# The latents' first-half split rows kept in the feed-forward block's tile, and the first-half rows of the latents and of the query latents made during the gate

## The chip, the cores and the metric

The kernel runs on one core of one Trainium2 chip. The metric is the device time of one execution in microseconds (us). Work on the core is spread over engines that each run their own list of instructions in order and meet only through semaphores: TensorE (PE) multiplies matrices, VectorE (DVE), ScalarE (ACT) and GpSimd (POOL) work on elements, and SyncE (SP) issues transfers.

## The reference

One inference step of a two-layer decoder with a width of 1024, for 512 prompt tokens and 64 sample tokens that share the weights. Layer 0 is a convolution mixer, a feed-forward block and a gated embedding; layer 1 is a latent attention mixer, a feed-forward block and a gated embedding. The change sits where layer 0 ends and layer 1 begins:

```python
        x = x + jax.nn.sigmoid(x @ W['ple_gate'][i]) * (ple[i] @ W['ple_proj'][i])   # end of layer 0
...
def shared_kv(x, pos, kv_in_g, w_dkv, kv_norm_g):
    h = rms_norm(x, kv_in_g)
    ckr = h @ w_dkv
    c_kv = rms_norm(ckr[..., :KV_LORA], kv_norm_g)
    k_rope = rope(ckr[..., KV_LORA:], pos)
...
    h = rms_norm(x, W['norm_mix_pre'][i])
    cq = rms_norm(h @ w_dq, q_norm_g)
```

So three products follow each other: the gate's (1024 x 1024), the shared latents' (1024 x 576) and the query latents' (1024 x 768). Both of the latter read the x that the gate has just updated, scaled by two different gains.

## The kernel before

**Layout.** Activations lie with channels on partitions: `X` holds x as 8 row tiles (m = 0 to 7) of 128 channels by 576 tokens, and the tokens are worked on in two halves, h = 0 and h = 1, of 288. Every float32 product is made of three matmuls of rounded operands: a number is split into a high part (ScalarE, a copy or a scaled copy, `split`, L779 and L781) and the rest (VectorE, `lo`, L1653 and L1657). Rows of activations so split live in `AH` and `AL`, 8 row tiles of 576 tokens; `BH` and `BL`, half as large, hold those of the feed-forward block's inner products and later those of the latents. Weights come by transfer to `RAW`, ScalarE writes their high part to `WH` (L729) and GpSimd the rest to `WL` (L1411, L1413).

**Products.** `product` on TensorE takes units in the order of `TILES`. A unit is one tile of 128 output channels by one half of the tokens: 8 row tiles times 3 matmuls (L2406, L2407, L2408) into one of four banks. A unit waits for its weights, for its bank to be emptied (a unit four later uses the same bank), and the first unit of each half waits row by row for `a_lo`, the count of finished low parts. The other engines empty a bank: for the gate VectorE multiplies by the embedding (L2057), for the latents and query latents it copies (L1706).

**The gate** (`gate0`) has 16 units: first half m 0 to 3, second half m 0 to 3, first half m 4 to 7, second half m 4 to 7. For each, ScalarE takes a sigmoid (L1153), VectorE multiplies (L2057) and adds to `X` (L2060). All of the first half of `X` is done after unit 11.

**The latents** (`dkv`) have 10 units: four of the first half, four of the second, then one of each for the rope channels. Their rows are called `kv`. **The query latents** (`dq`) have 12: two of the first half, two of the second, four, four. Their rows are called `mx`. Both sets of rows are written to `AH` and `AL`, at the same place, so `kv` waits until the gate's products of that half have been read (`read_before`), and `mx` until the latents' have.

**Order written out by hand.** On ScalarE and VectorE the first half's `kv` rows stand two by two behind the gate's units 12 to 15, then come the second half's eight `kv` rows. Next ScalarE squares `X` for the mean (16 tiles, added up on GpSimd, L1435 and L1438), takes two roots and squares the latents. Behind that stand the 16 high parts of `mx`. On VectorE the copies of the latents' units follow the `kv` rows, and the `mx` rows of the first half stand before the copy of the last latent unit. The order in which rows are counted is `SPLITS`.

Of the kernel before, what the change touches and what calls it, by code (L numbers as in the profile page):

```python
# [26 lines left out]
F32 = mybir.dt.float32  # L27
# [6 lines left out]
P = 128  # L34
# [163 lines left out]
for _c in range(NCH):  # L198
# [16 lines left out]
    [(v, h, n) for v, n in (("g0", KT), ("kv", KT), ("mx", KT), ("cq", QL // P), ("o", NH), ("ff1", KT), ("g1", KT))  # L215
     for h in range(2)]
# [42 lines left out]
def decoder_step(nc, io):  # L259
    with ExitStack() as ctx:  # L260
# [144 lines left out]

        def up_n(h, m):

            return 4 * h + m

        read_before = {"sw": "pw1", "kv": "gate0", "mx": "dkv", "cq": "dq", "ff1": "wob"}  # L410
# [310 lines left out]
        def _(act):  # L721
# [46 lines left out]
            def split(v, h, m, src):  # L768
                if v in read_before:
                    act.wait_ge(unit_done, unit_end(read_before[v], h))  # L770
                if v == "ff0":
                    act.wait_ge(unit_done, unit_end("pw2b" if h else "pw2", h))
                if v == "g0":
                    act.wait_ge(unit_done, UNIT0["ffb" if h else "ffa"] + FF_AT["U", NCH - 1, 3] + 1)
                if v == "g1":
                    act.wait_ge(unit_done, UNIT0["mlp1"] + CHUNK * (NCH - 1) + 4 * h + 4)
                g = gain_of[v]
                if g:
                    nc.scalar.activation(half(AH, m, h), src, ACT.Copy, scale=gain(g, m)).then_inc(a_hi, 1)  # L779
                else:  # L780
                    nc.scalar.activation(half(AH, m, h), src, ACT.Copy).then_inc(a_hi, 1)  # L781
# [373 lines left out]
            def gate(layer):  # L1155
                for n in range(2, 4):
                    sigmoid(layer, n)
                for n in range(4, 8):
                    sigmoid(layer, n)
                    hi_next()  # L1160
                for n in range(8, 12):
                    sigmoid(layer, n)

# [6 lines left out]
            def kv_split(h, first, last):  # L1170
                for m in range(first, last):
                    act.wait_ge(xg_done, XG(0, h, m))
                    split("kv", h, m, half(X, m, h))
# [466 lines left out]
        def _(dve):  # L1640
# [8 lines left out]
            def lo(v, h, m, src):  # L1649
                dve.wait_ge(a_hi, A(v, h, m))  # L1650
                g = gain_of[v]
                if g:
                    nc.vector.scalar_tensor_tensor(out=half(AL, m, h), in0=src, scalar=gain(g, m),  # L1653
                                                   in1=half(AH, m, h).bitcast(F32), op0=ALU.mult, op1=ALU.subtract)\
                        .then_inc(a_lo, 1)
                else:
                    nc.vector.tensor_tensor(half(AL, m, h), src, half(AH, m, h).bitcast(F32), ALU.subtract)\  # L1657
                        .then_inc(a_lo, 1)
# [430 lines left out]
            for m in range(KT):  # L2089
                lo("mx", 0, m, half(X, m, 0))  # L2090
# [311 lines left out]
        def _(pe):  # L2402
# [384 lines left out]
            product("dkv", "kv", 0, 5)  # L2787
            total("x2", 0)
            product("dkv", "kv", 5, 7)
            total("x2", 1)  # L2790
            product("dkv", "kv", 7)
# [390 lines left out]
```

## Time and profile before

| | us |
|---|---|
| median of 3 runs | 1836.27 |
| lowest and highest of them | 1832.54, 1839.76 |
| the profiled execution's own time | 1834.35 |
| its span in the profile | 1832.5 |
| TensorE busy in it | 1752.0 (96%) |

The busy share of an engine is the time in which it worked on something. Beside an instruction in a list of the trace stands, in square brackets, how long its engine had been idle before it and which instruction ended that. The granted clock is 1.00 when TensorE runs at its full 2.4 GHz and 0.50 at 1.2 GHz.

### The profile page before, as it was taken

The numbers are of one execution on the slowest core, as the hardware profiler recorded it, in microseconds if no ns is written. First come the engines' busy times: TensorE is split into PE (matmuls) and PEld (weight loads), VectorE is DVE, ScalarE is ACT, GpSimd is POOL, SyncE is SP. The second block draws the span as 40 slices with busy tenths as digits, with TensorE's granted clock in tenths as the row PEclk, the third lists the DMA queues.
The fourth block names the chain that finished last, engine by engine and source line by source line (L and its number), as shares of the span: only waits on it lengthen the run. The fifth ranks groups of instructions, "written<-read, shape, count | busy, mean of one in ns | idle before, by whom it ended". The sixth has DMA issues, their size and how long they took to land. (4 is left out here: it accounts for less than half of the span.)

```text
span 1832.5 us, 33511 instructions
## 1 busy us (share of the span) xinstructions
PE 1752.0 (96%) x12402; PEld 1582.9 (86%) x12402; DVE 915.1 (50%) x2227; ACT 739.6 (40%) x1463; POOL 950.6 (52%) x722
## 2 busy tenths in 40 slices
PE   6998899999999999999999899999989999999998
PEld 6997799998999999999766566666989999999988
DVE  5897799944323555573444444444262222222293
ACT  5565444454444444542233333333343222232332
POOL 4994699966899974653210000002545445555642
PEclk9998999999999999899999999999999999999999
DMA  7321455544354540323002155556412222222201
GB/s 208 107 82 55 130 168 163 163 149 139 127 172 162 161 139 12 119 69 119 5 0 79 34 170 151 163 152 193 154 52 88 69 92 92 92 69 70 91 24 53
DMA packets 183947, 198.57 MB, mean 108 GB/s; under 512 B 33066, under 2 KB 138116, under 8 KB 183827
## 3 DMA queue, kind: packets, MB, share of 16 engines
q1 hardware_dynamic: 179726, 194.28, 34.4%
q10 hardware_dynamic: 4100, 2.68, 0.5%
q8 instruction: 76, 1.25, 0.3%
q14 instruction: 45, 0.36, 0.1%
HBM read 192.14 MB, written 4.79 MB: 107 GB/s over the span
## 5 line engine op out<-in xcount | busy, mean ns | idle before, releaser
L1413 POOL TENSOR_TENSOR WL<-RAW,WH 128x1024 fp32r<-128x1024 f32 (+2 forms) x279 | 591.2, 2126 | 257.5 <-ACT WH L729 256.0
L2406 PE MATMUL bank<-AH,WH 128*128 128x288 f32 x2080 | 628.5, 302 | 32.7 <-DVE AL L1657 16.1
L2407 PE MATMUL bank<-AL,WH 128*128 128x288 f32 x2080 | 619.3, 298 | 0.0
L2408 PE MATMUL bank<-AH,WL 128*128 128x288 f32 x2080 | 618.9, 298 | 0.0
L2406 PEld LDWEIGHTS bank<-AH,WH 128*128 128x128 f32 x2080 | 396.6, 191 | 44.4 <-DVE AL L1657 18.8
L729 ACT ACTIVATE WH<-RAW 128x1024 fp32r<-128x1024 f32 (+1 forms) x281 | 292.1, 1045 | 269.0 <-PE bank L2408 268.9
L2407 PEld LDWEIGHTS bank<-AL,WH 128*128 128x128 f32 x2080 | 397.0, 191 | 0.6
L2408 PEld LDWEIGHTS bank<-AH,WL 128*128 128x128 f32 x2080 | 396.6, 191 | 0.0
L2406 PE MATMUL bank<-BH,WH 128*128 128x288 f32 (+1 forms) x1120 | 337.9, 302 | 13.1 <-DVE S L1706 3.8
L2408 PE MATMUL bank<-BH,WL 128*128 128x288 f32 (+1 forms) x1120 | 334.6, 299 | 0.0
L2407 PE MATMUL bank<-BL,WH 128*128 128x288 f32 (+1 forms) x1120 | 334.4, 299 | 0.0
L1411 POOL TENSOR_TENSOR WL<-RAW,WH 128x512 fp32r<-128x512 f32 (+1 forms) x69 | 88.0, 1275 | 438.2 <-ACT WH L729 438.0
L2406 PEld LDWEIGHTS bank<-BH,WH 128*128 128x128 f32 x1120 | 211.5, 189 | 18.1 <-issue 14.2
L2407 PEld LDWEIGHTS bank<-BL,WH 128*128 128x128 f32 x1120 | 211.7, 189 | 1.2
L2408 PEld LDWEIGHTS bank<-BH,WL 128*128 128x128 f32 x1120 | 211.5, 189 | 1.4
L1782 DVE SCALAR_TENSOR_TENSOR bank<-S,taps,bank 128x224 f32<-128x224 f32 x464 | 134.6, 364 | 0.0
L1983 DVE TENSOR_TENSOR prod<-R,bank 128x288 f32<-128x288 f32 x64 | 28.9, 454 | 176.3 <-ACT R L1079 100.5
L1992 DVE TENSOR_TENSOR Y<-Y,bank 128x288 f32<-128x288 f32 x112 | 50.7, 452 | 110.9 <-PE bank L2408 110.9
L1438 POOL TENSOR_TENSOR acc<-acc,sq 128x288 f32<-128x288 f32 x97 | 78.7, 818 | 33.7 <-ACT sq L747 29.0
L1586 POOL TENSOR_TENSOR BL<-prod,BH 128x288 fp32r<-128x288 f32 x64 | 51.4, 809 | 67.1 <-ACT BH L1083 67.1
L3008 PE MATMUL bank<-Y,prod 128*64 128x256 f32 x640 | 76.2, 384 | 0.4 <-ACT Y L1319 0.4
L1870 DVE TENSOR_TENSOR Y<-Y,bank 128x288 f32<-128x288 f32 x112 | 49.7, 447 | 49.5 <-PE bank L2408 49.5
(294 smaller groups left out, 2134.3 us busy)
## 6 DMA issues: line engine op xcount, KB each, us to landing
RAW<-in_w_up SPq DMA_DIRECT2D x48, 1024.0 KB, 5.4
RAW<-in_w_down SPq DMA_DIRECT2D x48, 1024.0 KB, 5.1
RAW<-in_cache_kv_latent SPq DMA_DIRECT2D x128, 256.0 KB, 2.8
RAW<-in_conv_pw SPq DMA_DIRECT2D x16, 512.0 KB, 7.2
RAW<-in_conv_pw SPq DMA_DIRECT2D x8, 1024.0 KB, 5.1
RAW<-in_ple_gate SPq DMA_DIRECT2D x8, 1024.0 KB, 5.1
RAW<-in_cache_k_rope SPq DMA_DIRECT2D x128, 32.0 KB, 2.8
RAW<-in_w_o SPq DMA_DIRECT2D x4, 1024.0 KB, 6.0
```

What stands on the lines that cost most here:

```text
L729: nc.scalar.activation(split_part(WH, d, q), raw_part(d, q), ACT.Copy).then_inc(hi_done, 1)
L1411: nc.gpsimd.tensor_tensor(dst[:, 0:a], src[:, 0:a], hi[:, 0:a], ALU.subtract)
L1413: nc.gpsimd.tensor_tensor(dst, src, hi, ALU.subtract).then_inc(lo_done, 1)
L1438: nc.gpsimd.tensor_tensor(dst, dst, src, ALU.add).then_inc(acc_done, 1)
L1586: nc.gpsimd.tensor_tensor(half(BL, m, h), prod[:, n % 2, :], half(BH, m, h).bitcast(F32), ALU.subtract).then_inc(u_lo, 1)
L1782: nc.vector.scalar_tensor_tensor(out=run if c < CW - 1 else out, in0=src, scalar=w, in1=run, op0=ALU.mult, op1=ALU.add).then_inc(conv_late, 1)
L1870: nc.vector.tensor_tensor(half(Y, m, h), half(Y, m, h), bank[u % BANKS][:, 0:H], ALU.add)\
L1992: nc.vector.tensor_tensor(half(Y, m, h), half(Y, m, h), bank[u % BANKS][:, 0:H], ALU.add)\
L2406: nc.tensor.matmul(out, wh, xh, start=first, stop=False)
L2407: nc.tensor.matmul(out, wh, xl, start=False, stop=False)
L2408: return nc.tensor.matmul(out, wl, xh, start=False, stop=last)
L3008: ins = nc.tensor.matmul(bank[2][64 * g:64 * g + 64, 0:256], q, k, start=c == 0, stop=c == 4)
```

## The change

The first half's `kv` rows are written to `BH` and `BL` instead of `AH` and `AL`: eight tiles of 288 fill the block's four of 576 exactly. They may be written as soon as the feed-forward block's last products are done, which is before the gate's first unit. With them out of the way, `AH` and `AL` of the first half are free once the gate's unit 11 has read them, and the first half's `mx` rows go there while the gate works on units 12 to 15. The second half stays as it was.

```diff
 SPLITS = ... +
-    [(v, h, n) for v, n in (("g0", KT), ("kv", KT), ("mx", KT), ...)  for h in range(2)]
+    [("g0", 0, KT), ("g0", 1, KT), ("kv", 0, KT), ("mx", 0, KT), ("kv", 1, KT), ("mx", 1, KT)] + ...
+        def place(v, h, m):
+            if (v, h) == ("kv", 0):
+                return half(BH, m // 2, m % 2), half(BL, m // 2, m % 2)
+            return half(AH, m, h), half(AL, m, h)
-        read_before = {"sw": "pw1", "kv": "gate0", "mx": "dkv", "cq": "dq", "ff1": "wob"}
+        read_before = {("sw", 0): "pw1", ("sw", 1): "pw1", ("kv", 1): "gate0", ("mx", 0): "gate0", ("mx", 1): "dkv", ...}
 # ScalarE
+                if (v, h) == ("kv", 0):
+                    act.wait_ge(unit_done, UNIT0["gate0"])
...
                 for n in range(4, 8):
                     sigmoid(layer, n)
                     hi_next()
+                    if layer == 0:
+                        kv_split(0, n - 4, n - 3)
                 for n in range(8, 12):
                     sigmoid(layer, n)
+                    if layer == 0 and n > 8:
+                        kv_split(0, n - 5, n - 4)
...
             for n in range(4):
                 sigmoid(0, 12 + n)
                 hi_next()
-                kv_split(0, 2 * n, 2 * n + 2)
+                if n == 0:
+                    kv_split(0, KT - 1, KT)
+                for m in range(2 * n, 2 * n + 2):
+                    split("mx", 0, m, half(X, m, 0))
             kv_split(1, 0, KT)
...
-            for h in range(2):
-                for m in range(KT):
-                    split("mx", h, m, half(X, m, h))
+            for m in range(KT):
+                split("mx", 1, m, half(X, m, 1))
 # VectorE
-            gate(0, 2, 12)
+            gate(0, 2, 4)
+            for n in range(4):
+                gate(0, 4 + n, 5 + n)
+                lo("kv", 0, n, half(X, n, 0))
+            for n in range(4):
+                gate(0, 8 + n, 9 + n)
+                if n:
+                    lo("kv", 0, 3 + n, half(X, 3 + n, 0))
             for n in range(4):
                 gate(0, 12 + n, 13 + n)
+                if n == 0:
+                    lo("kv", 0, KT - 1, half(X, KT - 1, 0))
                 for m in range(2 * n, 2 * n + 2):
-                    lo("kv", 0, m, half(X, m, 0))
+                    lo("mx", 0, m, half(X, m, 0))
...
             latent(8, 9)
-            for m in range(KT):
-                lo("mx", 0, m, half(X, m, 0))
             latent(9, 10)
 # TensorE: the latents' products read the first half's rows from BH and BL
+            def kv_rows(k, h):
+                return rows(Asrc, k, h) if h else rows(Bsrc, k // 2, k % 2)
-            product("dkv", "kv", 0, 5)
+            product("dkv", "kv", 0, 5, src=kv_rows)
```

No product, transfer or weight step is added or removed; the instructions of ScalarE and VectorE are the same in number and kind, only in another order and, for eight rows, at another place. The line numbers of the changed kernel are higher: ScalarE's sigmoid is L1162, its splits L788 and L790, its weight step L736; VectorE's gate lines are L2070 and L2073, its `lo` L1668, its copy L1719.

ScalarE, at the gate's units 3 to 5 (a sigmoid into `prod`, a weight step from `RAW` to `WH`). Before:

```order
L1153 ACTIVATE prod<-bank 128x288 x3
L729 ACTIVATE WH<-RAW 128x1024
L1153 ACTIVATE prod<-bank 128x288
L729 ACTIVATE WH<-RAW 128x1024
L1153 ACTIVATE prod<-bank 128x288
```

And now:

```order
L1162 ACTIVATE prod<-bank 128x288 x3
L736 ACTIVATE WH<-RAW 128x1024
L788 ACTIVATE BH<-X,gains 128x288
L1162 ACTIVATE prod<-bank 128x288
L736 ACTIVATE WH<-RAW 128x1024
```

One `kv` row of the first half stands behind each weight step, and behind the sigmoids of the units after them.

VectorE, at the gate's units 11 and 12. Before:

```order
L2057 TENSOR_TENSOR R<-prod,S 128x288
L2060 TENSOR_TENSOR X<-X,R 128x288
L1653 SCALAR_TENSOR_TENSOR AL<-X,gains,AH 128x288 x2
L2057 TENSOR_TENSOR R<-prod,S 128x288
L2060 TENSOR_TENSOR X<-X,R 128x288
```

And now:

```order
L2070 TENSOR_TENSOR R<-prod,S 128x288
L2073 TENSOR_TENSOR X<-X,R 128x288
L1668 SCALAR_TENSOR_TENSOR BL<-X,gains,BH 128x288
L1668 SCALAR_TENSOR_TENSOR AL<-X,gains,AH 128x288 x2
L2070 TENSOR_TENSOR R<-prod,S 128x288
```

Two `kv` rows stood behind unit 12; now the last `kv` row and two `mx` rows do, one more than before.

VectorE, from the gate's unit 15 through the latents' copies (`S<-bank`). Before:

```order
L2057 TENSOR_TENSOR R<-prod,S 128x288
L2060 TENSOR_TENSOR X<-X,R 128x288
L1653 SCALAR_TENSOR_TENSOR AL<-X,gains,AH 128x288 x10
L1706 COPY S<-bank 128x288 x6
L1678 RECIPROCAL R<-root 128x288
L1706 COPY S<-bank 128x288 x2
L1678 RECIPROCAL R<-root 128x288
L1706 COPY S<-bank 128x288
L1653 SCALAR_TENSOR_TENSOR AL<-X,gains,AH 128x288 x8
L1706 COPY S<-bank 128x288
L2095 TENSOR_TENSOR S<-S,R 128x576
L1653 SCALAR_TENSOR_TENSOR AL<-X,gains,AH 128x288 x8
```

And now:

```order
L2070 TENSOR_TENSOR R<-prod,S 128x288
L2073 TENSOR_TENSOR X<-X,R 128x288
L1668 SCALAR_TENSOR_TENSOR AL<-X,gains,AH 128x288 x10
L1719 COPY S<-bank 128x288 x6
L1691 RECIPROCAL R<-root 128x288
L1719 COPY S<-bank 128x288 x2
L1691 RECIPROCAL R<-root 128x288
L1719 COPY S<-bank 128x288 x2
L2115 TENSOR_TENSOR S<-S,R 128x576
L1668 SCALAR_TENSOR_TENSOR AL<-X,gains,AH 128x288 x8
```

Ten rows still stand between the gate's last sum and the first copy of a latent unit (two of `mx` and eight of `kv`, where it was two and eight of `kv`), and eight rows before the last latent unit's copy are gone.

## Rows read from the trace of the kernel before

**Rows 1.** The page: TensorE's part of the busy line, and the ended-last chain by engine.

```profile
PE 1752.0 (96%) x12402; PEld 1582.9 (86%) x12402; DVE 915.1 (50%) x2227; ACT 739.6 (40%) x1463; POOL 950.6 (52%) x722
...
PE 39%; DVE 2%; POOL 1%; ACT 1%; issue 0%; ACTq 0%; DVEq 0%; POOLq 0%
```

**Rows 2.** Stretches: length, PE, PEld, DVE, ACT, POOL busy (instructions), clock, DMA.

```profile
725.00:730.00 5.00, 5.00 (x39) 4.85 (x37) 4.97 (x5) 3.66 (x7) 4.52 (x4) 1.00 0.00 0
730.00:735.00 5.00, 2.46 (x9) 1.79 (x9) 4.97 (x8) 4.80 (x12) 2.86 (x3) 0.74 0.05 5
735.00:740.00 5.00, 5.00 (x25) 5.00 (x25) 5.00 (x7) 2.35 (x6) 4.28 (x6) 0.58 0.96 334
770.00:775.00 5.00, 4.48 (x23) 4.43 (x24) 4.86 (x11) 3.89 (x10) 0.15 (x1) 0.67 0.00 0
```

**Rows 3.** Timeline of PE where the latents' units begin: start, length, instruction, [idle before].

```profile
728.35 0.29 PE L2406 MATMUL bank<-AH,WH 128*128 128x288 f32 x1
...
729.80 0.29 PE L2408 MATMUL bank<-AH,WL 128*128 128x288 f32 x1
731.64 0.40 PE L2406 MATMUL bank<-AH,WH 128*128 128x288 f32 x1 [1.55 <-DVE AL L1653]
...
739.30 0.30 PE L2408 MATMUL bank<-AH,WL 128*128 128x288 f32 x1
```

**Rows 4.** Timeline of PE where the query latents' units begin.

```profile
766.92 0.29 PE L2408 MATMUL bank<-AH,WL 128*128 128x288 f32 x1
769.17 0.37 PE L2406 MATMUL bank<-AH,WH 128*128 128x288 f32 x1 [1.96 <-DVE AL L1653]
...
773.47 0.29 PE L2406 MATMUL bank<-AH,WH 128*128 128x288 f32 x1
```

**Rows 5.** Timeline of DVE from the gate's unit 12 to the latents' first copies.

```profile
720.76 2.69 DVE L1653 SCALAR_TENSOR_TENSOR AL<-X,gains,AH 128x288 fp32r<-128x288 f32 x2 [0.42 <-ACT AH L779]
...
730.07 2.97 DVE L1653 SCALAR_TENSOR_TENSOR AL<-X,gains,AH 128x288 fp32r<-128x288 f32 x2
732.96 0.44 DVE L2057 TENSOR_TENSOR R<-prod,S 128x288 f32<-128x288 f32 x1
...
733.81 7.83 DVE L1653 SCALAR_TENSOR_TENSOR AL<-X,gains,AH 128x288 fp32r<-128x288 f32 x10
741.57 0.81 DVE L1706 COPY S<-bank 128x288 f32<-128x288 f32 x2
```

**Rows 6.** Timeline of POOL in the same stretch: weight steps, then sums of squares.

```profile
720.38 1.29 POOL L1411 TENSOR_TENSOR WL<-RAW,WH 128x512 fp32r<-128x512 f32 x1 [13.25 <-ACT WH L729]
...
731.23 1.49 POOL L1413 TENSOR_TENSOR WL<-RAW,WH 128x512 fp32r<-128x512 f32 x1
...
735.61 6.71 POOL L1438 TENSOR_TENSOR acc<-acc,sq 128x288 f32<-128x288 f32 x7
```

**Rows 7.** Timeline of DVE, one row alone (POOL idle beside it), at 733.7 to 734.2.

```profile
733.81 0.51 DVE L1653 SCALAR_TENSOR_TENSOR AL<-X,gains,AH 128x288 fp32r<-128x288 f32 x1
```

**Rows 8.** Timeline of ACT: a weight step of dq, then the 16 rows of mx.

```profile
754.07 1.06 ACT L729 ACTIVATE WH<-RAW 128x1024 fp32r<-128x1024 f32 x1 [0.81 <-PE bank L2408]
...
766.98 6.92 ACT L779 ACTIVATE AH<-X,gains 128x288 fp32r<-128x288 f32 x16
```

**Rows 9.** Timeline of DVE: the second half's mx rows.

```profile
774.30 3.53 DVE L1653 SCALAR_TENSOR_TENSOR AL<-X,gains,AH 128x288 fp32r<-128x288 f32 x8
```

**Rows 10.** The DMA view, 730 to 760: dq's weights, KB each, us to landing.

```profile
RAW<-in_w_dq SPq DMA_DIRECT2D x3, 1024.0 KB, 10.5
```

**Rows 11.** Timeline of PE at two single waits elsewhere.

```profile
495.97 0.37 PE L2406 MATMUL bank<-BH,WH 128*128 128x288 f32 x1 [1.68 <-DVE Y L1868]
...
1756.03 0.37 PE L2406 MATMUL bank<-BH,WH 128*128 128x288 f32 x1 [1.66 <-DVE S L1706]
```

**Rows 12.** Stretches round these two waits, columns as in rows 2.

```profile
494.00:502.00 8.00, 6.32 (x49) 6.11 (x48) 4.29 (x8) 2.51 (x3) 8.00 (x7) 1.00 0.42 139
1754.00:1762.00 8.00, 6.34 (x37) 6.14 (x37) 8.00 (x22) 3.42 (x9) 1.88 (x2) 0.79 0.00 1
```

More of the change, by code:

```diff
@@ L214 @@
 SPLITS = [("x0", 0, KT), ("x0", 1, KT), ("sw", 0, KT), ("ff0", 0, KT), ("sw", 1, KT), ("ff0", 1, KT)] + \
-    [(v, h, n) for v, n in (("g0", KT), ("kv", KT), ("mx", KT), ("cq", QL // P), ("o", NH), ("ff1", KT), ("g1", KT))
-     for h in range(2)]
+    [("g0", 0, KT), ("g0", 1, KT), ("kv", 0, KT), ("mx", 0, KT), ("kv", 1, KT), ("mx", 1, KT)] + \
+    [(v, h, n) for v, n in (("cq", QL // P), ("o", NH), ("ff1", KT), ("g1", KT)) for h in range(2)]
 A = Order([(v, h, m) for v, h, n in SPLITS for m in range(n)])
@@ L768, in split @@
             def split(v, h, m, src):
-                if v in read_before:
-                    act.wait_ge(unit_done, unit_end(read_before[v], h))
+                if (v, h) in read_before:
+                    act.wait_ge(unit_done, unit_end(read_before[v, h], h))
+                if (v, h) == ("kv", 0):
+                    act.wait_ge(unit_done, UNIT0["gate0"])
                 if v == "ff0":
@@ L778, in split @@
                 if g:
-                    nc.scalar.activation(half(AH, m, h), src, ACT.Copy, scale=gain(g, m)).then_inc(a_hi, 1)
+                    nc.scalar.activation(place(v, h, m)[0], src, ACT.Copy, scale=gain(g, m)).then_inc(a_hi, 1)
                 else:
-                    nc.scalar.activation(half(AH, m, h), src, ACT.Copy).then_inc(a_hi, 1)
+                    nc.scalar.activation(place(v, h, m)[0], src, ACT.Copy).then_inc(a_hi, 1)
             act.dma_start(ident[:], io["consts"][:, 0:P]).then_inc(consts, 16)
@@ L1160, in gate, with kv_split @@
                     hi_next()
+                    if layer == 0:
+                        kv_split(0, n - 4, n - 3)
                 for n in range(8, 12):
                     sigmoid(layer, n)
+                    if layer == 0 and n > 8:
+                        kv_split(0, n - 5, n - 4)
+            def kv_split(h, first, last):
+                for m in range(first, last):
+                    act.wait_ge(xg_done, XG(0, h, m))
+                    split("kv", h, m, half(X, m, h))
             sigmoid(0, 0)
@@ L1168, in _ @@
             gate(0)
[L1170 to L1173, printed above, removed]
             for n in range(4):
@@ L1650, in lo @@
                 dve.wait_ge(a_hi, A(v, h, m))
-                g = gain_of[v]
+                g, (high, low) = gain_of[v], place(v, h, m)
                 if g:
-                    nc.vector.scalar_tensor_tensor(out=half(AL, m, h), in0=src, scalar=gain(g, m),
-                                                   in1=half(AH, m, h).bitcast(F32), op0=ALU.mult, op1=ALU.subtract)\
-                        .then_inc(a_lo, 1)
-                else:
-                    nc.vector.tensor_tensor(half(AL, m, h), src, half(AH, m, h).bitcast(F32), ALU.subtract)\
-                        .then_inc(a_lo, 1)
+                    nc.vector.scalar_tensor_tensor(out=low, in0=src, scalar=gain(g, m), in1=high.bitcast(F32),
+                                                   op0=ALU.mult, op1=ALU.subtract).then_inc(a_lo, 1)
+                else:
+                    nc.vector.tensor_tensor(low, src, high.bitcast(F32), ALU.subtract).then_inc(a_lo, 1)
             def row(st, h):
@@ L2786, in _ @@
             product("gate0", "g0", 1)
-            product("dkv", "kv", 0, 5)
+            def kv_rows(k, h):
+                return rows(Asrc, k, h) if h else rows(Bsrc, k // 2, k % 2)
+            product("dkv", "kv", 0, 5, src=kv_rows)
             total("x2", 0)
-            product("dkv", "kv", 5, 7)
+            product("dkv", "kv", 5, 7, src=kv_rows)
             total("x2", 1)
-            product("dkv", "kv", 7)
+            product("dkv", "kv", 7, src=kv_rows)
             product("dq", "mx", 0, 1)
```

2 lines of the change are left out of this document (added).

## The prediction

> **What bounds the kernel now.** I read the page first. TensorE is busy for 1752.0 of 1832.5 us, and where the chain that ended last can be followed, it is nearly all TensorE [rows 1]. So the time changes by what TensorE idles or does at half clock, and by nothing else; an element engine matters where TensorE waits for it. Next I read the stretches round layer 1's start. The reader is to see two holes. From 730 to 735 TensorE is busy for 2.46 us, and the granted clock averages 0.74, then 0.58 up to 740; from 770 to 775 it averages 0.67 [rows 2]. The timelines give their size.
>
> Pace: the first latent unit's twelve matmuls from 728.35 to 729.80 start 1.45/11 = 0.132 us apart [rows 3], so a unit of 24 takes 3.17.
>
> *First hole.* After 729.80 the next matmul could start at 729.93. It starts at 731.64, kept by a low part of a `kv` row. From that one to the one at 739.30, where the spacing is short again, there are 26 matmuls; at 0.132 the last would start at 729.93 + 3.43 = 733.36. Lost: 739.30 - 733.36 = **5.9 us** [rows 3].
>
> *Second hole.* After 766.92 the next could start at 767.05. It starts at 769.17, after 1.96 of idling for a low part of an `mx` row, and fifteen matmuls later the full pace is back at 773.47. At 0.132 that would be 767.05 + 1.98 = 769.03. Lost: **4.4 us** [rows 4].
>
> Both are waits for rows, plus the half clock that follows. The rows are late since they are made only when the product before has let go of `AH` and `AL`.
>
> **Part 1: `kv` rows of the first half move to the block's tile.** They are now made behind the gate's units 4 to 12. The last would be ready where the first `kv` row pair is now, at about 722 [rows 5], and TensorE asks for it first at 728.35. The first hole closes for its own reason: +5.9. What hides the rows are the gate's units of 3.17 us each, in which VectorE has two instructions for the gate; a row adds 0.51 alone [rows 7] and up to about 1.5 beside a GpSimd weight step (2.97 for two, [rows 5]). Even three at 1.5 would be 4.5 against 3.17 and the banks give four units of grace; see the second rival. Queues passed: on ScalarE the rows stand behind the weight steps, not ahead of them, so the weights keep their place; reading `BH` for `AH` changes no matmul.
>
> **Part 2: first half's `mx` rows move behind units 12 to 15.** +4.4, if all else is ready when TensorE gets to the query latents. Their first weight step stood at 754.07 and was kept by TensorE itself, so it comes earlier with it [rows 8]. The query latents' weights are loaded once the gate's last sum is done and take 10.5 us to land [rows 10]; the sum ended about 733.9 [rows 5] and will end some 0.45 later (below), so they are there by about 746, and the weight step, 3 to 4.5 us ahead of its 754.07, will ask for them at about 750. The second half's `mx` rows stay where they are, but ScalarE has eight rows ahead of them fewer, 3.5 of 6.92 us [rows 8], and VectorE takes 3.53 for them [rows 9]; TensorE needs the first of them only two units (6.3 us) and two sums into the query latents. I cost them at nothing; without that cover they would cost a wait of 1 to 2 us.
>
> **Part 3: a new wait.** This is the term that the diff does not say. A unit needs its bank emptied, and the latents' fifth unit uses the first one's. VectorE empties that bank only behind the ten rows that still stand after the gate's last sum: the copy starts at 741.57 [rows 5]. Before, TensorE was so late that this never showed. Now four units run without a hole: 728.35 + 4 x 3.17 = 741.0. How late is the copy? VectorE has one row more behind unit 12 than before. Ten instructions there take 732.96 - 720.76 = 12.2 us [rows 5], most of them as long as the GpSimd instruction beside them (1.29 to 1.49, [rows 6]); the last such weight step ends at 732.72, and from then on VectorE is at 0.43 to 0.51 a piece [rows 5, 7]. The pace up to 732.7 is thus set by GpSimd's instructions, whose number does not change, and the row added is pushed out behind them, at 0.45. Its bounds are 0.43 and 1.5. I take 0.45: the copy then runs from 742.0 to 742.5. The second half's rows keep their pace of about one per GpSimd sum, 6.71/7 = 0.96 [rows 6], and the last is ready at 742.1, before TensorE asks. So TensorE waits 742.5 - 741.0 = 1.5, and its first matmul after a wait takes 0.40 instead of 0.29 [rows 3]: **-1.6 us**.
>
> The trace's overlap of VectorE and GpSimd shows each two-input VectorE instruction held until the GpSimd one ends (2.97 for two) while copies out of a bank are not (0.81 for two, beside a GpSimd sum) [rows 5, 6]. The Trainium skill, page "SBUF — State Buffer", section "Who interferes with whom", has this as a lock held for a whole instruction; read strictly, the row added costs a whole GpSimd instruction, and the copy comes 1.0 later than I take it. By that the sum below would be 7.8.
>
> **Sum.** 5.9 + 4.4 - 1.6 = 8.7 us, on the profiled execution 1834.35 - 8.7 = 1825.6. That execution lies 1.9 under the median of 1836.27, so for a median I say **1827.6**, which is 0.47% less. Behind the query latents every engine follows TensorE again, so I give none of it back later.
>
> **Rivals.**
>
> *The new wait also costs the clock.* Two single waits elsewhere are alike, 1.68 and 1.66 us [rows 11], and after one the clock stayed at 1.00 over 8 us, after the other it averaged 0.79 [rows 12]. An average of 0.79 is 0.21 x 8/0.5 = 3.4 us at half, in which TensorE does the work of about 1.7. So the gain would be 8.7 - 1.7 = 7.0: 1829.3. If it falls for twice that, as after the first hole (0.26 x 5 + 0.42 x 5 over 0.5 = 6.8 us, [rows 2]), 5.3: 1831.0. The skill's page "TensorE: Matmul & The Clock Gate", section "What's actually happening", says that the activity is judged at moments not tied to the program; by that this would differ between executions of one kernel. For: one of two alike. Against: it is a single wait with full work on both sides.
>
> *VectorE becomes the bound of the gate (the slower side).* Every gate unit from 4 on has a row beside its product and sum. If GpSimd held VectorE at 1.5 for each of the three, in all twelve units, VectorE would fall behind by 12 x (4.5 - 3.17) = 16 us. It may be 9.5 behind (three units) before a bank keeps TensorE, so 6.5 are lost in the gate, and the copy of the latents' first unit would come 16 later, another 11: in all 17 lost, with 10.3 won, and at least 3 for the clock: slower by about 10, 1846. It decides at a copy later than about 741.0 + 10.3 = 751.3. Against: GpSimd has weight steps only beside eight of the units, some 2.8 us of each 3.17, and VectorE's lag ends with each; near 720 it had caught up (idle 0.42, [rows 5]).
>
> *The bank is free in time.* If VectorE's rows beside GpSimd go quicker than I think, or TensorE's four units slower, the wait shrinks to nothing: 10.3, 1826.0. With the scatter of a measurement this reads as more than 0.5%.
>
> *It does not do what it says.* If the first `mx` rows were held by something else, such as the gate's reads of `AH`, part 2 would be lost: 4.3, 1832.0. Against: unit 11 ends well before unit 12's sigmoid, behind which they stand.
>
> **Chances.** As summed 45%; with the clock 29%; with the copy later by a whole lock or more, 6 to 8 us won, 9%; bank free 9%; half of it only 4%; slower 4%. The range takes in 10.3 won at the low end and the double clock fall at the high, each with the 2 to 3 us by which single runs differ (1832.54 to 1839.76): 1822 to 1833.5. A measurement of this kernel tells about 0.5% (9.2 us) from no change. My forecast is just inside it, so scatter decides: faster by over 0.5% 0.36, within 0.5% 0.60, slower 0.04.
>
> **What would show it.** In the profile after: the first latent unit runs through without a wait; the fifth starts after about 1.5 us of idling that a VectorE copy (now L1719) ends, not a row; the first query latent unit starts 0.13 after the last latent matmul, and the clock stays at 1.00 there. Wrong would be: a wait inside the gate's units 8 to 15, a fifth unit kept by a row, the query latents kept by a weight step or the transfer, or a clock of 0.5 after the new wait.

## The result: 3.1 us less, and the profile after

| us | before | changed |
|---|---|---|
| median (22 runs each) | 1836.32 | 1833.19 |
| lowest and highest | 1832.54, 1839.76 | 1821.86, 1835.05 |
| the profiled execution's own time | 1834.35 | 1821.86 |
| its span | 1832.5 | 1820.1 |

The ratio is 0.9978 with a 95% interval of 0.9971 to 0.9984: faster by 3.1 us, or 0.2%, where 8.7 us were forecast. The executions of the changed kernel lie up to 13 us apart, and the profiled one is the fastest of them. I therefore took a second profile of the changed kernel as it is (r1, below). Its execution took 1835.04 us, the longest of r1's eleven and 1.9 over their median, at a mean granted clock of 0.981. That clock is the usual one: 23 of the 33 executions of the changed kernel show 0.981 or 0.982, where 25 of 27 of the kernel before, timed beside r1, show 0.983 to 0.985. All that follows on where the gain went is read from r1's profile; the first profile is shown beside it, since it has the same instructions.

**The place of the change.** First the stretches after, in the profiled execution of the changed kernel, columns as in rows 2:

```profile
725.00:730.00 5.00, 5.00 (x40) 5.00 (x39) 4.97 (x5) 4.01 (x9) 4.59 (x5) 1.00 0.00 0
730.00:735.00 5.00, 5.00 (x40) 5.00 (x39) 4.97 (x10) 3.95 (x10) 2.28 (x3) 1.00 0.20 45
735.00:740.00 5.00, 4.88 (x37) 4.64 (x35) 5.00 (x6) 2.27 (x6) 4.28 (x6) 1.00 1.05 365
740.00:745.00 5.00, 3.78 (x27) 3.71 (x28) 2.51 (x6) 2.46 (x6) 4.24 (x7) 1.00 1.09 346
760.00:765.00 5.00, 5.00 (x39) 4.95 (x38) 3.21 (x4) 4.39 (x11) 4.62 (x5) 1.00 0.06 19
765.00:770.00 5.00, 5.00 (x38) 4.84 (x37) 4.97 (x10) 0.81 (x2) 1.04 (x1) 1.00 0.01 3
```

Of [rows 2], the 2.46 us of TensorE with a clock of 0.74 are now 5.00 at 1.00, and the 4.48 at 0.67 are gone too. Both holes are closed. What came in their place, on TensorE and on VectorE:

```profile
739.59 0.29 PE L2428 MATMUL bank<-BH,WL 128*128 128x288 f32 x1
741.22 0.37 PE L2426 MATMUL bank<-AH,WH 128*128 128x288 f32 x1 [1.34 <-issue]
```

```profile
719.35 1.23 DVE L1668 SCALAR_TENSOR_TENSOR BL<-X,gains,BH 128x288 fp32r<-128x288 f32 x1 [0.42 <-ACT BH L788]
...
730.15 1.97 DVE L1668 SCALAR_TENSOR_TENSOR AL<-X,gains,AH 128x288 fp32r<-128x288 f32 x2
732.05 0.45 DVE L2070 TENSOR_TENSOR R<-prod,S 128x288 f32<-128x288 f32 x1
...
732.91 7.84 DVE L1668 SCALAR_TENSOR_TENSOR AL<-X,gains,AH 128x288 fp32r<-128x288 f32 x10
740.67 1.54 DVE L1719 COPY S<-bank 128x288 f32<-128x288 f32 x4
```

TensorE idles 1.34 us ahead of the fifth latent unit. The list names no releaser ("issue"), but VectorE's first copy out of a bank runs from 740.67 to about 741.1, and the matmul follows it: this is the wait for the bank. The clock stays at 1.00 through it.

**The whole program.** Three single waits that both kernels have, of 1.45, 2.08 and 1.66 us, cut the program at the same three matmuls. Between the first two lie the gate from its fifth unit on, the latents and the query latents ("the place of the change"); between the second and third lies what is behind it, the attention above all ("the middle"). These stretches of TensorE, from marker to marker, are in order: before, changed as first profiled, and changed in r1. Columns: length, busy (instructions), clock, DMA share, GB/s.

```profile
687.42:825.10 137.68, 129.00 (x892) 0.94 0.25 67
825.10:1756.03 930.93, 910.13 (x6397) 0.99 0.31 96
```

```profile
686.06:815.07 129.01, 124.25 (x891) 0.97 0.26 71
815.07:1743.05 927.98, 907.57 (x6397) 0.99 0.31 97
```

```profile
688.86:818.09 129.23, 124.43 (x891) 0.97 0.26 71
818.09:1755.95 937.86, 918.43 (x6397) 0.98 0.31 96
```

At its place the change wins 8.7 us (137.68 - 129.01), or 8.5 in r1. In the middle, with the same 6397 matmuls, r1 gives back 6.9 (937.86 - 930.93). The medians are 3.1 us apart, so of some 8.6 won the usual execution gives back about 5.5. Taking the clock record of the trace together, TensorE runs at half clock in the middle for 13.7 us before, 10.2 in the first profile and 34.1 in r1.

**Where in the middle.** The difference sits in one stretch, the last two heads of layer 1's attention. Before:

```profile
1010.00:1020.00 10.00, 6.79 (x25) 3.55 (x26) 4.06 (x16) 3.39 (x10) 0.00 (x0) 0.96 0.00 0
1020.00:1030.00 10.00, 8.54 (x37) 6.23 (x35) 5.05 (x14) 2.21 (x6) 0.00 (x0) 0.70 0.21 59
1030.00:1040.00 10.00, 8.60 (x64) 6.36 (x64) 3.85 (x17) 3.25 (x6) 0.00 (x0) 1.00 0.21 61
```

The changed kernel in r1, which is some 7 us earlier there:

```profile
1003.00:1013.00 10.00, 7.35 (x16) 4.04 (x16) 3.00 (x12) 2.05 (x6) 0.00 (x0) 0.66 0.00 0
1013.00:1023.00 10.00, 9.86 (x30) 6.34 (x31) 3.46 (x10) 1.63 (x6) 0.00 (x0) 0.55 0.07 17
1023.00:1033.00 10.00, 8.91 (x24) 5.39 (x23) 2.73 (x7) 1.76 (x4) 0.00 (x0) 0.50 0.34 103
1033.00:1043.00 10.00, 9.16 (x76) 7.37 (x74) 5.62 (x21) 4.77 (x13) 0.00 (x0) 0.92 0.00 0
```

A stretch of 10 us with a mean clock of 0.70 holds 0.30 x 10 / 0.5 = 6.0 us at half. So before it was 6.8 us (0.04 + 0.30), and in r1 27.4 (0.34 + 0.45 + 0.50 + 0.08), though TensorE is the busier there. Two waits on the softmax open the stretch, as the timeline of r1 has them:

```profile
1003.63 0.96 PE L2925 MATMUL bank<-ident,scaled 128*128 128x128 f32 x4 [1.05 <-DVE scaled L2236]
...
1013.14 0.33 PE L2925 MATMUL bank<-ident,prod 128*128 128x128 f32 x1 [2.16 <-DVE prod L2236]
```

Before, these two are as long, and a third of 1.52 us comes behind them, which in r1 is 0.41:

```profile
1011.40 0.66 PE L2901 MATMUL bank<-ident,scaled 128*128 128x128 f32 x4 [1.05 <-DVE scaled L2216]
...
1017.69 0.33 PE L2901 MATMUL bank<-ident,prod 128*128 128x128 f32 x1 [2.16 <-DVE prod L2216]
...
1030.05 0.66 PE L2901 MATMUL bank<-ident,scaled 128*128 128x128 f32 x4 [1.52 <-DVE scaled L2216]
```

In r1 the clock record has half clock from 1003.8 for 6.8 us, from just behind the first wait, and again from 1014.1 for 20.5, from just behind the second. Before it has 6.8 us from 1019.1.

Nothing of the change runs there: no rows, no weights, no instruction in another order. What differs is when the waits come, and what the clock does after them.

### The profile page after: what moved, and what is told of

Its sections match the earlier page's. It is cut to its first block and busy times, and to the rows that moved or that the text cites. A ratio compares the mean times of both kernels' runs of the same rounds, so it can differ in the third digit from the quotient of the medians.

```text
span 1820.1 us, 33511 instructions
## 1 busy us (share of the span) xinstructions
PE 1744.7 (96%) x12402; PEld 1576.9 (87%) x12402; DVE 921.5 (51%) x2227; ACT 740.4 (41%) x1463; POOL 952.2 (52%) x722
## 5 line engine op out<-in xcount | busy, mean ns | idle before, releaser
L2426 PE MATMUL bank<-AH,WH 128*128 128x288 f32 x2040 | 614.1, 301 | 28.6 <-DVE AL L1671 15.3
L2427 PE MATMUL bank<-AL,WH 128*128 128x288 f32 x2040 | 605.6, 297 | 0.0
L2428 PE MATMUL bank<-AH,WL 128*128 128x288 f32 x2040 | 605.5, 297 | 0.0
L2426 PEld LDWEIGHTS bank<-AH,WH 128*128 128x128 f32 x2040 | 387.3, 190 | 39.0 <-DVE AL L1671 17.6
L736 ACT ACTIVATE WH<-RAW 128x1024 fp32r<-128x1024 f32 (+1 forms) x281 | 292.1, 1045 | 261.7 <-PE bank L2428 261.2
L2427 PEld LDWEIGHTS bank<-AL,WH 128*128 128x128 f32 x2040 | 387.6, 190 | 0.6
L2428 PEld LDWEIGHTS bank<-AH,WL 128*128 128x128 f32 x2040 | 387.4, 190 | 0.0
L2426 PE MATMUL bank<-BH,WH 128*128 128x288 f32 (+1 forms) x1160 | 348.8, 301 | 13.5 <-DVE S L1719 3.8
L2428 PE MATMUL bank<-BH,WL 128*128 128x288 f32 (+1 forms) x1160 | 345.3, 298 | 0.0
L2427 PE MATMUL bank<-BL,WH 128*128 128x288 f32 (+1 forms) x1160 | 345.2, 298 | 0.0
L2427 PEld LDWEIGHTS bank<-BL,WH 128*128 128x128 f32 x1160 | 218.3, 188 | 1.2
L1453 POOL TENSOR_TENSOR acc<-acc,sq 128x288 f32<-128x288 f32 x97 | 78.5, 815 | 32.2 <-ACT sq L754 27.4
```

The source lines that it names most:

```text
L736: nc.scalar.activation(split_part(WH, d, q), raw_part(d, q), ACT.Copy).then_inc(hi_done, 1)
L1453: nc.gpsimd.tensor_tensor(dst, dst, src, ALU.add).then_inc(acc_done, 1)
L2426: nc.tensor.matmul(out, wh, xh, start=first, stop=False)
L2427: nc.tensor.matmul(out, wh, xl, start=False, stop=False)
L2428: return nc.tensor.matmul(out, wl, xh, start=False, stop=last)
```

## The experiments

They came in three groups, each beside runs of the kernel before on its own chip.

**First group: is it real, and which part does what?** The theory was the prediction's, the two holes against the new bank wait; its rival was that the gain is lost further on, by the clock. r1 and r2 are the changed kernel and the one before, as they are.

> The changed kernel unaltered, for the spread of its times and a second profile. Its profiled execution took 1821.9 us at a mean granted clock of 0.989, yet its median is 1833.2 and most of its executions show 0.981 or 0.982. Theory 1 (clock): the mechanism of the change works in every execution as in the profile (new wait of 1.3 us, both holes closed), and the 11 us between are stretches at half clock: 0.007 x 1831 / 0.5 = 26 us more of them, costing some 12. It expects a profile that is either near 1822 with 0.989, or near 1833 with 0.982 and six to eight more pieces of 3.4 us at half clock, while the waits of TensorE are the same to 0.1 us. Theory 2 (work): in the slower executions a wait or a transfer is longer; it expects TensorE's idle time to be larger by several us at the same clock pieces.

Measured: 1833.14 median of 11 (1827.14 to 1835.04), ratio 0.9978 (0.9968 to 0.9987). The small gain is real, and its profile is the one read above. Over the whole program it has 68.3 us of half clock where the first profile has 41.3, so the theory of the clock held.

> The kernel before, unaltered, as one of the kernels under test, for the clock of each of its executions beside those of the changed one. Theory 1 (clock): its executions lie at 1835 to 1837 with a mean clock near 0.985 each, as in its profile, so that the changed kernel's usual 0.982 is a loss of clock that came with the change. Theory 2 (work): its clock varies as that of the changed kernel does, and the difference of the medians is not a matter of clock.

Measured: 1836.23 (1835.37 to 1842.21), ratio 1.0001 (0.9992 to 1.001). Place of the change 137.8 us, middle 931.0, with 13.7 us of half clock: the same as in the first profile of before. The 6.9 us given back are thus no accident of which execution of before was profiled, though r1's is one of the slower ones of the changed kernel. Ten of the eleven mean clocks are 0.983 or 0.984, as expected.

r3 has part 1 alone: the `kv` rows of the first half in `BH` and `BL`, the `mx` rows where they were. The diff shows ScalarE; VectorE's `lo` of `mx` moves back likewise.

```diff
-    [("g0", 0, KT), ("g0", 1, KT), ("kv", 0, KT), ("mx", 0, KT), ("kv", 1, KT), ("mx", 1, KT)] + \
+    [("g0", 0, KT), ("g0", 1, KT), ("kv", 0, KT), ("kv", 1, KT), ("mx", 0, KT), ("mx", 1, KT)] + \
-        read_before = {... ("mx", 0): "gate0", ...}
+        read_before = {... ("mx", 0): "dkv", ...}
                 for m in range(2 * n, 2 * n + 2):
-                    split("mx", 0, m, half(X, m, 0))
...
+            for h in range(2):
+                for m in range(KT):
+                    split("mx", h, m, half(X, m, h))
```

> Part 1 alone: the latents' first-half rows go to the block's tile during the gate; all 16 rows of the query latents stay where they were. My step by step account expects the first hole (5.9 us) closed, a wait for a bank of about 1 us at the fifth latent unit (VectorE has two rows fewer behind each of the gate's last units than in the changed kernel, seven in all, so the copy comes up to 3 us earlier and the wait may vanish) and the second hole of 4.4 us unchanged: 5 to 6 us less at an equal clock elsewhere. Theory 1 (clock) adds that the time can be off this by several us either way with the mean clock moving along; the rival, that the gain is limited by work, expects half of the changed kernel's 3 us.

Measured: 1834.05 (1832.88 to 1839.08), ratio 0.9991 (0.9982 to 1.0): 2.2 us less in the median, where 5 to 6 were expected at an equal clock. In its profile, of an execution 2.5 us over that median, 4.7 us are won at its place:

```profile
686.71:819.68 132.97, 125.92 (x891) 0.96 0.26 69
819.68:1757.55 937.87, 918.65 (x6397) 0.98 0.31 96
```

The middle is 6.9 longer than before, within 0.01 us that of r1, with the same 34.1 us at half, of which 23.9 lie in the last heads and 6.8 at 937. Only three of the eleven executions have so low a clock (0.980 or 0.981); the others show 0.983 or 0.984. Without the two `mx` rows behind the last gate sum, the copies begin early enough for the bank, while the query latents still wait:

```profile
729.72 5.95 DVE L1667 SCALAR_TENSOR_TENSOR AL<-X,gains,AH 128x288 fp32r<-128x288 f32 x7
735.60 1.17 DVE L1718 COPY S<-bank 128x288 f32<-128x288 f32 x3
```

```profile
762.26 0.37 PE L2425 MATMUL bank<-AH,WH 128*128 128x288 f32 x1 [2.84 <-DVE AL L1667]
```

The 4.7 us are not all the edit's. Behind the first marker, where TensorE's work and waits are the same in both kernels, the clock came back sooner in this profile (columns as in rows 2):

```profile
686.71:696.71 10.00, 9.43 (x56) 8.85 (x57) 8.70 (x19) 5.55 (x12) 3.36 (x3) 0.83 0.00 1
687.42:697.42 10.00, 9.43 (x46) 8.86 (x47) 6.29 (x16) 4.05 (x10) 2.51 (x2) 0.66 0.00 0
```

The first line is r3, the second before; r1 has 0.66 too, and so has every other profile here but that of r9. Between r1 and r9, whose instructions are the same at the place of the change, this difference makes 1.5 us (129.23 - 127.75). I estimate from it that part 1 wins 3.2 us net and part 2, with the new wait, 8.5 - 3.2 = 5.3. A middle as long as r1's can come without part 2; how often it does, one profile doesn't tell.

r4 takes the bank wait out of the changed kernel, by three copies ahead of the rows that stood before them.

```diff
-            for m in range(KT):
-                lo("kv", 1, m, half(X, m, 1))
...
-            latent(0, 6)
+            for m in range(KT):
+                if m in (0, 2, 5):
+                    n = (0, 2, 5).index(m)
+                    latent(n, n + 1)
+                lo("kv", 1, m, half(X, m, 1))
+            latent(3, 6)
```

> The changed kernel with VectorE's copies of the first three latent units moved up between the second half's kv rows (ahead of rows 0, 2 and 5), so that the fifth unit finds its bank empty. If the new wait is VectorE's place in its list, it goes from 1.3 us to under 0.3, and nothing else moves: 1.2 to 1.5 us less at equal clock. If the new wait is what costs the clock in the usual executions, the median falls by 3 us or more and the mean clock rises; if the clock falls elsewhere, the median falls by 1.4 us or scatters with the clock.

Measured: 1826.34 (1821.85 to 1828.24, 5 runs), ratio 0.994 (0.9926 to 0.9953). The copies now begin at 734.11, 735.94 and 738.89, and the view of TensorE's waits from 730 to 790 has one entry left:

```profile
PE bank L2428 <- DVE Y L1719: 0.2, 1, 0.2
```

```profile
686.36:814.26 127.90, 124.23 (x891) 0.97 0.27 72
814.26:1748.06 933.80, 914.04 (x6398) 0.99 0.31 96
```

The bank wait was worth 1.3 us (129.23 - 127.90), what TensorE idled for it: no clock in it. Yet the median fell by 6.8 from r1. A fall of 3 us or more was to be the sign that the new wait costs the clock; but in r1 too the clock is 1.00 from 740 to 750. Between the two profiles the middle alone is 4.1 shorter, with 23.9 us at half for 34.1, though the edit touches nothing there. It looks as if a shift of 1.3 us ahead of the middle changes it by more than its own size; the second group tests this.

**Second group: does a shift alone do that?** Two theories: the moment at which the last heads' waits come sets what the clock does (position), or added work costs its own length and no more. Each kernel computes the same as its base; it has extra matmuls ahead of the ninth unit of `dq`, which the unit's own first matmul overwrites. Twenty (r5, r8) take 2.6 us at the pace of [rows 3], six (r6) 0.8 and thirteen (r7) 1.7.

```diff
+                    for _ in range(20 if (phase, n) == ("dq", 8) else 0):
+                        nc.tensor.matmul(b, wpart(d, 0, t)[0], half(AH, 0, h), start=True, stop=True)
```

> The changed kernel with 20 matmuls more in the ninth query latent unit, whose result is overwritten: 20 x 0.132 = 2.6 us of pure full-pace TensorE work, nothing else. Every later instruction comes 2.6 us later. Theory P (position): what the changed kernel gives back near 1000 to 1035, where its clock stayed at half for 6.9 and 20.5 us against 6.8 in the kernel before, is decided by when that stretch comes and not by its work. Then a shift of 2.6 us can make the kernel faster in spite of the added work: I expect at most 1831 and a mean clock of 0.985 or more. Theory W (work): the half clock there follows from the waits of the stretch itself; the time goes up by 2.6 us to about 1835.8 with the clock near 0.982.

Measured: 1834.08 (1826.34 to 1836.2, 12 runs), 0.9976. At most 1831 was expected of position, so that value missed. The place of the change is 2.7 longer, but the median only 0.9, and the ratio hardly moved (0.9976 for 0.9978): neither theory has the number. Four of the twelve executions lie at 1826 to 1829 with a clock of 0.987 to 0.989, seven at 1833.9 to 1836.2 with 0.982 or 0.983.

> The kernel before with 6 such matmuls: 0.8 us of work. Theory P: the kernel before stands well by position alone, so a shift as small as this, towards where the changed kernel stands, can cost it much more than the work: 1840 to 1845 and a mean clock of 0.982 or less, with a long piece of half clock at 1015 to 1045. Theory W: 1837.1 at 0.984.

Measured: 1839.25 (1830.03 to 1842.47), 1.0006 (0.9992 to 1.0021). Against the 1835.86 of the kernel before in this group that is 3.4 us for 0.8 of work, just short of the 1840 to 1845 that position expected. The long piece of half clock that it expected is not in the profile, of an execution 1.5 us under the median: the longest there has 6.8 us. By the interval alone the time can't be told from no change, since the runs scatter over 12 us; but six of the twelve have a mean clock of 0.979 to 0.981, and only one of the 29 executions of the kernel before beside them.

> The kernel before with 13 such matmuls: 1.7 us of work. Theory P: as with 6, the time is off the straight line by several us, up or down, with the mean clock; I expect 1840 or more. Theory W: 1838.0 at 0.984.

Measured: 1841.57 (1833.06 to 1845.97), 1.0021 (1.0005 to 1.0037), 5.7 us for 1.7 of work, and over the 1840 that position expected. The ratio alone would not decide it, since the work's own 1.7 us (1.0009) lies in its interval. The mean clocks tell more: nine of the twelve executions show 0.982 or less, and three of the 29 of the kernel before in this group. The profile, of an execution 1.7 us over the median, has the long half clock:

```profile
686.74:826.47 139.73, 131.04 (x904) 0.94 0.24 66
826.47:1764.17 937.70, 918.42 (x6397) 0.98 0.31 96
```

```profile
1010.00:1020.00 10.00, 8.19 (x22) 4.61 (x20) 2.56 (x10) 2.76 (x7) 0.00 (x0) 0.66 0.01 2
1020.00:1030.00 10.00, 8.59 (x29) 5.84 (x29) 4.62 (x15) 1.90 (x6) 0.00 (x0) 0.61 0.00 0
1030.00:1040.00 10.00, 8.91 (x22) 5.03 (x22) 2.73 (x7) 1.75 (x4) 0.00 (x0) 0.50 0.37 118
```

This is the run that separates the loss from the change: a kernel with neither part of it, shifted by 1.7 us, has mostly executions of low clock, and one of them has the same middle (937.70 against r1's 937.86) and the same 34.1 us at half.

> The version with VectorE's copies moved up, with 20 such matmuls more (2.6 us). Its profile had a piece of 17.0 us of half clock at 1007.8. Theory P: the shift can shorten it to 6.8 as in the kernel before, worth up to 5 us, so the kernel comes out at 1824 to 1826 in spite of the added work. Theory W: 1826.3 + 2.6 = 1829.0.

Measured: 1829.22 (1825.5 to 1832.14), 0.9953, 2.9 over r4 for 2.6 of work. Here the theory of work alone has its 1829.0, and position missed its 1824 to 1826. The profiled execution is the longest of the six, 2.9 over their median, so the 27.3 us at half in its middle need not be the usual ones. So the moment matters (r6, r7), but how far a given shift lengthens the half clock could not be told ahead.

**Third group: take the waits away.** If the clock falls at the last heads' two waits, work in place of the idling should end it wherever the program stands. Four and nine matmuls of 128x512, whose result is overwritten, fill the waits of 1.05 and 2.16 us; the third, of 1.52 us, is left. All else is as it was.

```diff
             def head_turn(hd, qb):
                 n = 4 * hd + qb
+                for _ in range({(NH - 2, 3): 4, (NH - 1, 0): 9}.get((hd, qb), 0)):
+                    nc.tensor.matmul(bank[0][:, 0:TP], BH[:, 0, 0:P], BH[:, 0, 0:TP], start=True, stop=True)
```

> The changed kernel with matmuls whose result nobody reads in TensorE's two longest waits of the attention's last heads: 4 ahead of the last scores of head 6 (wait of 1.05 us) and 9 ahead of the first of head 7 (wait of 2.16 us), each 128x512, about 0.21 us at full clock, so that they fit into the waits. Theory P: the clock falls at one of these two waits when it comes at a bad position and then stays at half through the long matmuls behind (20.5 us in the profile of the usual execution, 6.9 before it). With the waits filled it should not fall at 1003 nor at 1011: at least 15 us less at half clock, 0.41 us each, so 6 us less, at a median near 1827 with little spread. Rival R: the clock follows the kind of the work behind (float32 matmuls and transposes), not the waits; the half clock then stays and the median is 1833 to 1834, or higher by the filling.

Measured, on the changed kernel: 1825.87 (1821.86 to 1826.83, 6 runs), 0.9941 (0.9925 to 0.9958), 7.3 less than without the filling; 1827 was expected, and 1833 or more if the kind of work behind set the clock. The middle, and its late stretch:

```profile
687.05:814.80 127.75, 122.96 (x892) 0.99 0.26 72
814.80:1742.62 927.82, 909.98 (x6411) 1.00 0.31 97
```

```profile
1000.00:1010.00 10.00, 9.90 (x44) 6.08 (x42) 4.37 (x16) 3.17 (x10) 0.00 (x0) 1.00 0.01 2
1010.00:1020.00 10.00, 7.79 (x43) 5.11 (x43) 4.89 (x13) 2.81 (x7) 0.00 (x0) 1.00 0.42 118
1020.00:1030.00 10.00, 8.94 (x78) 7.09 (x78) 5.62 (x21) 5.00 (x14) 0.00 (x0) 1.00 0.00 0
```

No half clock is left there in this execution, which is 3.6 us under the median of the six. Four of the others have clocks of 0.987 and 0.988 for its 0.990, which is some 7 to 11 us more at half; where, no profile of them shows. The 13 us between 33 executions have become 5 between six.

> The kernel before with the same filling. Theory P: in its usual execution the clock falls only for 6.8 us at 1019; with the waits filled that goes, worth 2.8 us: 1833.4. If P holds for both, the changed kernel with filling stands below this one by what the change wins at its place, 8.6 us. Rival R: 1836 or more.

Measured, on the kernel before: 1833.07 (1831.19 to 1835.45), 0.9986 (0.9975 to 0.9996), where 1833.4 was expected. Its profiled execution lies at the median.

```profile
687.65:825.44 137.79, 129.09 (x891) 0.94 0.25 67
825.44:1753.16 927.72, 909.97 (x6410) 1.00 0.32 97
```

The middle is now the same in both (927.72 and 927.82). With the filling in both kernels the change is worth 1833.07 - 1825.87 = 7.2 us in medians, and (0.9986 - 0.9941) x 1836 = 8.3 in ratios. Each interval is some 2 to 3 us wide to either side, so both agree with the 8.7 forecast. The two places differ by 10.0 us in these profiles, 1.5 of which is the clock behind the first marker (above).

> Copies moved up and the two waits filled. Theory P: 1.4 us under the changed kernel with filling, at about 1823 to 1825, with less spread than the copies alone (1821.9 to 1828.2). Rival R: 1826.5 or more.

Measured, r4 with the filling: 1824.8 (1822.18 to 1826.81), 0.9937 (0.9921 to 0.9953), inside the 1823 to 1825 expected. Its profile, at the median, has 3.4 us of half clock left in the last heads, from 1020.6.

> As the one before, with 13 more such matmuls (0.132 us each, 1.7 us) in TensorE's wait of 2.08 us for the second half's rows of the query heads' product. At half clock for 3.4 to 6.8 us behind that wait now; without it 1.4 to 2.8 us less: 1821 to 1823. If several short waits row by row behind it are enough for the clock to fall, no change.

r12 adds to r11 thirteen matmuls in the wait of 2.08 us ahead of the second half's first unit of `uq`:

```diff
+                    for _ in range(13 if phase == "uq" and n == [x[0] for x in TILES[phase]].index(1) else 0):
+                        nc.tensor.matmul(b, wpart(d, 0, t)[0], half(AH, 0, 0), start=True, stop=True)
```

Measured: 1824.55 (1820.1 to 1825.85), 0.9931 (0.9915 to 0.9948). That misses the 1821 to 1823 expected. The wait of 2.08 us is gone from its profile and with it the half clock behind it, but 6.8 us stand in the last heads, from 1018.1, at the third wait, which nothing fills:

```profile
1018.41 1.12 PE L2931 MATMUL bank<-ident,scaled 128*128 128x128 f32 x4 [1.52 <-DVE scaled L2238]
```

It has the lowest median of all, 11.6 us under the kernel before in its group and clearly under both kernels; r9, r11 and r12 can't be told from each other.

**All profiles side by side.** Length of the place of the change and of the middle, both from marker to marker, and the time at half clock in the middle, in order of the latter. Each row is one execution; the last column says how far it lies from the median of its kernel's run. r12 has no second marker and is left out.

| kernel | place | middle | at half | from median |
|---|---|---|---|---|
| r9, changed, filled | 127.8 | 927.8 | 6.8 | -3.6 |
| r10, before, filled | 137.8 | 927.7 | 6.8 | -0.2 |
| changed, first profile | 129.0 | 928.0 | 10.2 | -11.3 |
| r11, early copies, filled | 128.1 | 929.0 | 10.2 | -0.1 |
| before | 137.7 | 930.9 | 13.7 | -2.0 |
| r6, before + 0.8 | 138.6 | 931.6 | 17.1 | -1.5 |
| r4, early copies | 127.9 | 933.8 | 23.9 | 0.0 |
| r8, early copies + 2.6 | 130.6 | 936.0 | 27.3 | +2.9 |
| r5, changed + 2.6 | 131.9 | 937.0 | 30.7 | -0.2 |
| r7, before + 1.7 | 139.7 | 937.7 | 34.1 | +1.7 |
| r1, changed | 129.2 | 937.9 | 34.1 | +1.9 |
| r3, part 1 alone | 133.0 | 937.9 | 34.1 | +2.5 |

The first column follows the edits, but for the 1.5 us by which r3's and r9's are shorter by the clock behind the first marker; the second follows the third: from top to bottom 10.1 us for 27.3 more at half, 0.37 for each. At half clock TensorE does in 1 us the work of 0.5, so some of the loss would have been waiting anyway.

## Why the prediction was wrong

**Part 1 and part 2** hold. In the stretches after, both holes are gone, and r3 tells the parts apart: some 3.2 us for the first alone by the estimate above, where 5.9 were put. The difference went into r3's second hole, as TensorE came to it earlier: it begins with 2.84 us of idling instead of the 1.96 of [rows 4], and 6.8 us of half clock follow instead of 3.4, together up to 0.9 + 1.7 = 2.6. Part 2 then closed that larger hole and brought some 5.3 with its bank wait, where 4.4 - 1.6 = 2.8 were put. The forecast took both holes as they stood before, which is right for their sum; the expectation of r3, which left the second hole unchanged, was wrong in that.

**Part 3** holds: a wait of 1.34 us ahead of the fifth latent unit, where 1.5 were put, ended by a copy and not by a row. The copies begin at 740.67; counted from the first marker, 1.36 us earlier here, that is 742.03 on the clock of the kernel before, and 742.0 was forecast. The price of the row added behind unit 12 is right. From the first row behind that unit to the gate's last product VectorE takes 732.05 - 719.35 = 12.70 us, against 12.20 in [rows 5]: 0.50 more for one row more, where 0.45 was taken and up to 1.5 was the bound. The Trainium skill, page "SBUF — State Buffer", section "Who interferes with whom", has a VectorE instruction with two inputs in SBUF contend with a GpSimd instruction that reads it. The trace agrees for the single instruction (1.23 us for the row at 719.35, beside 0.51 alone in [rows 7]); counted over the whole stretch, the row added costs 0.50 us and no such hold of its own. That this is because the number of GpSimd's instructions did not rise, as the forecast argued, fits but was not tested.

**The sum** at its place is right: 8.7 forecast, 8.5 and 8.7 measured, 7.2 to 8.3 with the waits filled. That the measured 1833.19 lies just inside the range of 1822 to 1833.5, and the change within 0.5%, is luck: the high end was made of a fall of the clock at the new wait, which did not come.

**The step that failed** is the last one: "Behind the query latents every engine follows TensorE again, so I give none of it back later." The engines do follow, and none of the waits at the last heads is longer. But TensorE's clock does not follow the instructions. In r1's execution 6.9 of the 8.5 us are given back some 190 us behind the place of the change, nearly all at the last two heads, where TensorE stays at half clock for 27 us instead of 7; by the medians it is about 5.5 of 8.6. That a shift without the change brings the low clock is shown by r7, in nine of twelve executions. That the loss hangs on the waits is shown by r9 and r10: with two of the three filled, the difference of the medians is back at 7.2. r11 and r12 add that the clock can still fall, for 3.4 or 6.8 us, about the third wait, as it did in the first profile of the changed kernel (1014.2, with the wait ending at 1014.32). The forecast reckoned with the clock only at the wait that the change makes; it had a rival for it there, with 1829.3 or 1831.0. That rival is wrong in its place (the clock is 1.00 round the new wait, and r4 finds 1.3 us in it) and right only in its kind. The forecast's argument against it, a single wait with full work on both sides, is sound and was not asked of the waits already there: between 1010 and 1030 before, TensorE was busy for 6.79 and 8.54 us of 10, with the clock down to 0.70. That was in the trace, outside the stretches that I read.

**The other rivals.** VectorE did not become the bound of the gate, as the two full stretches from 725 to 735 show; the bank was not free in time; and the first `mx` rows were held by nothing else.

**What is open.** Which moment of the waits makes the half clock long. r5 and r8 were shifted by the same work and did not lose or win as position would have had it, and executions of one kernel differ as well. No run here shows the rule, only that both the waits and their moment take part. A run with all three waits filled was not made. Outside the two stretches r1 lies 2.3 us and r2 1.5 us over the first profile of before (766.2 and 765.4 against 763.9, the span less both stretches); that was not followed.

## What to carry to other kernels

A saving ahead of a stretch in which TensorE idles now and then is not safe until that stretch has been looked at: read the granted clock over the whole program, not only round the change, and count each stretch already below 1.00 as a place where a shift may cost or bring several us. Where such waits can't be removed, a few matmuls whose result is overwritten make the time both lower and steadier (7.3 us less here, and six executions 5 us apart where 33 were 13 apart), and make later changes worth what they say. When a median moves less than the place of the change does, cut both traces at the same waits and compare the pieces. See first where the profiled execution stands among the others: by its time and its mean clock, one profile may be 11 us under the median or 3 over it.

## What the runs showed of the hardware

- The clock can stay at 1.2 GHz through work that hardly pauses: in r1 from 1013 to 1033 TensorE is busy for 18.8 of 20 us, at 0.55 and 0.50, and the record has one unbroken piece of 20.5 us from 1014.1. Before, the longest there was 6.8.
- Two executions of one kernel can differ by 24 us of half clock (10.2 and 34.1 in the middle), or 10 us of time, with the longest wait of the last heads at 2.2 us in both. The Trainium skill, page "TensorE: Matmul & The Clock Gate", section "What's actually happening", says that the same kernel runs a different number of its first matmuls at the lower clock from run to run. The traces show such a variation in the middle of a program: 10 us are 0.5% of it, more than the change brought in the median.
- Added TensorE work of 1.7 us ahead of such a stretch moved the median by 5.7 us (ratio 1.0005 to 1.0037), and 0.8 us by 3.4, though the interval of the latter takes in no change and that of the former 1.7 us; what the shift did is plainer in the mean clocks, 0.982 or less in nine of twelve executions against three of 29.
